# When GpSimd asks for an expert's rows: ahead of the scatters of results, or behind their landing

## The chip, the core and the metric

The kernel runs on one core of one Trainium2 chip. The metric is the device time of one launch in microseconds. The kernel before takes 1613.18 us, the median of 3 runs (1612.21 to 1613.86).

## The reference

One block of a residual encoder over 512 tokens of width 1024, with 16 meta tokens ahead of them, in float32. A convolution branch and an mLSTM branch read one normalised stream and are merged through an output projection. Then comes the part that this change touches, a mixture of 32 experts of which each token takes 4:

```python
logits = xt @ router_w + router_b
top_val, top_idx = lax.top_k(logits, 4)
gates = softmax(top_val)
...
hcat = xb @ w1[e] + b1[e]                      # 1024 -> 2048, the rows xb of expert e
h_glu, h_lin = split(hcat, 2)
act = h_glu * sigmoid(1.702 * h_glu) * (h_lin + 1.0)    # both halves clamped at 7 before
y = act @ w2[e] + b2[e]                        # 1024 -> 1024
...
out = einsum('nk,nkd->nd', gates, ys[dest])    # each token's 4 results, weighted
```

A last normalisation follows, and the meta tokens are dropped.

## The kernel before

The first third of the time is the two branches and the router; then the experts run one after the other. Each engine has its own program, and the programs meet only at semaphores.

An expert has up to 96 rows (slots), in three groups of 32 (TG = 3). Its weights are 12 chunks of 1 MB: 8 of the first layer, 4 of the second. They stand in a ring of 12 buffers, so SP asks for a chunk of the next expert as soon as TensorE has used up that buffer (`load_block`, issues at L480 for the first layer and L484 for the second).

TensorE (`expert`, L1595) multiplies the first layer for all three groups (`hidden`, L1601), then the second layer of group 0 (`second(0)`, L1630). Then it turns the next expert's rows: `x_transposes(n + 1)` (L1588) waits until these have landed in `xs` (`xs_in`) and for VectorE's transposed activations, and transposes `xs` into PSUM. Its end counts `xs_used` up, and ScalarE copies the turned rows out. Then come `second(1)` and `second(2)`.

VectorE adds the second bias to each group's result and writes it to `y_out` (L2109, counted by `y_made`). Before it overwrites `y_out` in the next expert it waits for the step counter `idx_step` (L2102).

GpSimd moves the rows, by indirect DMAs that its own queue issues. `xs` is one buffer, so the rows of expert n + 2 can be asked for only when expert n + 1's have been turned, in the middle of expert n. Per expert n the order is: copy the row numbers for the scatters (`row_now`, L749); wait for `xs_used`; `gather` (L699): copy the token numbers (L701), wait for the copy, a small addition on `carrier` (L690) that counts `idx_step`, and the indirect read of up to 96 rows of 4 KB into `xs` (L695). Then, for each of the three groups: wait for `y_made`, a carrier addition, and an indirect write of 128 rows of 1 KB to `y_rows` (L761). Then it waits until all three writes have landed (`y_stored`, L765) and makes one more carrier addition (L766), which is what frees `y_out`. An index out of range moves no row; that fills the unused slots, and the gathers past the last expert move no rows at all.

The last expert stands outside the loop: its results stay on the core and go to the output sums through TensorE. Expert 30's `y_stored` lets SP load the 8 MB of results (`load_results`, L546) that VectorE sums (L2156) at the end.

`idx_step` counts every copy and carrier addition of GpSimd, seven per expert (IDX = 4 + TG), so each wait on it names a position in GpSimd's order.

Of the kernel before, what the change touches and what calls it, by code (L numbers as in the profile page):

```python
# [108 lines left out]
def hybrid_block(nc, x, meta_tokens, norm_mix_g, w_in, b_in, conv_dw_w, conv_dw_b, conv_ln_g, conv_ln_b,  # L109
# [3 lines left out]
    with ctx:  # L113
        def sem(name):
            return ctx.enter_context(nc.semaphore(name))
# [252 lines left out]
        xs_in, xs_used, xT_made, idx_step = sem("xs_in"), sem("xs_used"), sem("xT_made"), sem("idx_step")  # L368
# [42 lines left out]
        IDX = 4 + TG  # L411
# [160 lines left out]
        def _(pool):  # L572
# [115 lines left out]
            def carry_wait(i):  # L688

                nc.gpsimd.tensor_tensor(carrier[:, 1 + i:2 + i], carrier[:, 0:1], carrier[:, 0:1], ALU.add).then_inc(idx_step, 1)  # L690

            def request_rows():

                carry_wait(0)
                pool.indirect_dma_start(out=xs, out_offset=None, in_=u2_dram,  # L695
                                        in_offset=bass.IndirectOffsetOnAxis(ap=token_now, axis=0),
                                        bounds_check=last_token, oob_is_err=False).then_inc(xs_in, 16)

            def gather(n, copied):  # L699

                nc.gpsimd.tensor_copy(token_now, token_of[:, bass.ds(n, 1)]).then_inc(idx_step, 1)  # L701
                pool.wait_ge(idx_step, copied)
                request_rows()
# [40 lines left out]
            with pool.Fori(0, passes) as q:  # L744

                def rows_of_expert(e):

                    n = q * NE + e
                    nc.gpsimd.tensor_copy(row_now, row_of[:, :, bass.ds(n, 1)].rearrange("p t o -> p (t o)")).then_inc(idx_step, 1)  # L749

                    pool.wait_ge(xs_used, n + 2)
                    gather(n + 2, n * IDX + 4)
                    return n

                with pool.Fori(0, NE - 1) as e:
                    n = rows_of_expert(e)
                    for t in range(TG):

                        pool.wait_ge(y_made, n * TG + (t + 2))
                        carry_wait(1 + t)  # L760
                        pool.indirect_dma_start(out=y_dram, out_offset=bass.IndirectOffsetOnAxis(ap=row_now[:, t:t + 1], axis=0),  # L761
                                                in_=y_out[:, t], in_offset=None, bounds_check=last_row,
                                                oob_is_err=False).then_inc(y_stored, 16)

                    pool.wait_ge(y_stored, (q * (NE - 1) + e + 1) * (16 * TG))  # L765
                    carry_wait(1 + TG)  # L766

                n = rows_of_expert(NE - 1)
                for t in range(TG):
                    pool.wait_ge(y_made, n * TG + (t + 2))  # L770
                    carry_wait(1 + t)
                carry_wait(1 + TG)
# [913 lines left out]
        def _(dve):  # L1686
# [377 lines left out]
            with dve.Fori(0, passes) as q:  # L2064
# [94 lines left out]
                def add_products(m):  # L2159

                    i, first_bank = TILE_ORDER[m], 4 if m % 2 else 0
                    dve.wait_ge(last_mm, q * LAST_MMS + (2 + m))
                    dve.wait_ge(sum_step, q * STEPS_OF_SUM + (3 + SEL_STEPS + max(c for c, (j, _) in enumerate(SUMS) if j == i)))
                    rows = h_res[:, i].rearrange("p (g n) -> p g n", g=CG)
                    nc.vector.tensor_tensor(rows, rows, banks[:, first_bank:first_bank + CG, 0:GRP], ALU.add).then_inc(summed, 1)
# [41 lines left out]
```

## Time and profile before

| what | value |
|---|---|
| median of 3 runs | 1613.18 us |
| the profiled execution, its own time | 1609.97 us |
| its span, first to last instruction | 1608.2 us |
| TensorE matmul busy | 1576.0 us, 98% of the span |
| VectorE, ScalarE, GpSimd busy | 44%, 19%, 27% |
| share of TensorE in the chain of waits | 93% |
| memory traffic | 492.32 MB, 306 GB/s over the span |
| granted TensorE clock | 0.994 of full |

The chain of waits follows the work that ended last back to what released it; a stretch in which it holds one engine alone is bound by that engine. The busy share of TensorE says less, since matmuls overlap. The timelines show single instructions in order of time with the idle time before each and what ended it. For a DMA the timeline's duration is that of its issue; the landing is in other views. The software queue (q0) holds what GpSimd issues, q1 what SP issues. The expert part spans 546 to 1585 us, some 32.3 us per expert; experts are counted from 0.

### The profile page before, as it was taken

What the parts mean: (1) busy time and instruction counts of PE and PEld (TensorE: products, weight loads), DVE (VectorE), ACT (ScalarE), POOL (GpSimd) and SP (SyncE); (2) the same over time, 40 slices, a digit from 0 to 9 for tenths busy, and PEclk for the clock granted to TensorE, in tenths of its full rate; (3) what the DMA queues carried; (4) which work ended last, traced back from release to release, by engine and by line L of the source; (5) the groups of instructions that cost most, each with busy time, mean ns of one, the idle gap of its engine ahead of it and who ended that gap; (6) DMA issues with size and microseconds to landing.
All of it is one profiled execution on the core that took longest, in us unless ns stands there. A gap on an engine that the chain in (4) does not pass through costs nothing.

```text
span 1608.2 us, 38334 instructions
## 1 busy us (share of the span) xinstructions
PE 1576.0 (98%) x16202; PEld 1170.8 (73%) x16202; DVE 708.9 (44%) x1441; ACT 311.4 (19%) x472; POOL 434.2 (27%) x509
## 2 busy tenths in 40 slices
PE   7999999999999899999999999999999999999997
PEld 6998988887889456766676777675676666677644
DVE  4799898026152434323432343234323432343248
ACT  5333134256122211000100010001100110011002
POOL 7334334362433631111121112111211121112113
PEclk9999999999999999999999999999999999999999
DMA  7553242320275399999999999999999999999995
GB/s 216 157 184 106 80 144 92 105 79 27 88 305 200 127 378 413 402 414 412 411 394 411 407 411 395 410 406 407 394 409 407 406 396 410 409 410 397 408 406 211
DMA packets 130772, 492.32 MB, mean 306 GB/s; under 512 B 15434, under 2 KB 73282, under 8 KB 81060
## 3 DMA queue, kind: packets, MB, share of 16 engines
q1 hardware_dynamic: 111924, 463.83, 73.5%
q0 software_dynamic: 9168, 16.78, 3.3%
q10 hardware_dynamic: 9632, 11.03, 2.1%
q8 instruction: 35, 0.57, 0.2%
q14 instruction: 13, 0.11, 0.0%
HBM read 475.53 MB, written 24.87 MB: 311 GB/s over the span
## 4 chain that ended last, share of the span: by engine, by line
PE 93%; POOL 1%; DVE 1%; ACT 1%; SPq 1%; another core or an unknown queue 1%; issue 1%; DMA 1%; POOLq 0%; DVEq 0%; ACTq 0%
PE banks L1601 41%; PE banks L1129 27%; PE banks L1630 21%; PE banks L1588 2%; DMA stage<-in_w_in_dram 1%; SPq L457 0%; PE banks L1488 0%; POOL h_res L782 0%; DVE h_res L2156 0%; PE banks L1361 0%; POOL w_lo L622 0%; POOL w_lo L631 0%; POOL small L609 0%; PE banks L1262 0%
## 5 line engine op out<-in xcount | busy, mean ns | idle before, releaser
L1601 PE MATMUL banks<-w_ring,xT 128*32 128x512 f32 x6144 | 679.7, 593 | 5.7 <-ACT xT L1083 5.0
L1601 PEld LDWEIGHTS banks<-w_ring,xT 128*32 128x32 f32 x6144 | 404.4, 110 | 256.7 <-issue 107.9
L1630 PE MATMUL banks<-w_ring,actT 128*32 128x256 f32 x6144 | 366.5, 380 | 0.1
L1630 PEld LDWEIGHTS banks<-w_ring,actT 128*32 128x32 f32 x6144 | 271.6, 110 | 80.0 <-issue 9.9
L2081 DVE TENSOR_TENSOR hid<-banks,bias_now 128x512 f32<-128x512 f32 x96 | 63.9, 666 | 473.3 <-PE banks L1601 473.3
L631 POOL TENSOR_TENSOR w_lo<-stage,w_hi 128x2048 fp32r<-128x2048 f32 x38 | 175.3, 4612 | 258.1 <-ACT w_hi L827 258.1
L1098 ACT ACTIVATE sig<-hid 128x256 f32<-128x256 f32 x96 | 40.0, 417 | 843.5 <-DVE hid L2082 843.5
L1129 PE MATMUL banks<-u_hi,w_hi 128*128 128x264 f32 (+1 forms) x528 | 176.8, 335 | 0.9 <-POOL w_lo L622 0.9
L1129 PE MATMUL banks<-u_hi,w_lo 128*128 128x264 f32 (+1 forms) x528 | 175.1, 332 | 0.0
L1129 PE MATMUL banks<-u_lo,w_hi 128*128 128x264 f32 (+1 forms) x528 | 174.7, 331 | 0.0
L701 POOL COPY token_now<-token_of 96x1 int32 x32 | 5.9, 183 | 543.9 <-PE banks L1588 543.9
L1771 DVE SCALAR_TENSOR_TENSOR banks<-conv_in,taps,banks 128x512 f32<-128x512 f32 x224 | 151.0, 747 | 0.1
L2109 DVE TENSOR_TENSOR y_out<-banks,bias_now 128x256 f32<-128x256 f32 x96 | 40.7, 424 | 177.2 <-PE banks L1630 168.3
L1129 PEld LDWEIGHTS banks<-u_hi,w_hi 128*128 128x128 f32 x528 | 99.6, 189 | 11.0 <-POOL w_lo L622 1.1
L1129 PEld LDWEIGHTS banks<-u_lo,w_hi 128*128 128x128 f32 x528 | 99.6, 189 | 10.1
L1129 PEld LDWEIGHTS banks<-u_hi,w_lo 128*128 128x128 f32 x528 | 99.6, 189 | 9.5 <-issue 0.2
L690 POOL TENSOR_TENSOR carrier<-carrier 1x1 f32<-1x1 f32 x161 | 30.5, 190 | 261.1 <-DMA y_rows<-y_out,row_now 153.5
L761 POOL DMA_INDIRECT y_rows<-y_out,row_now x93 | 93.3, 1003 | 15.2 <-issue 15.2
L827 ACT ACTIVATE w_hi<-stage 128x2048 fp32r<-128x2048 f32 x40 | 76.4, 1910 | 104.9 <-PE banks L1129 99.0
L2091 DVE TENSOR_TENSOR act_v<-hid,sig 128x256 f32<-128x256 f32 x96 | 60.6, 631 | 3.3
L2094 DVE STREAM_TRANSPOSE actT<-act_v 128x256 f32<-128x256 f32 x96 | 42.8, 445 | 3.3
L1105 ACT ACTIVATE xT<-banks 128x384 f32<-128x384 f32 x64 | 27.9, 488 | 77.4 <-PE banks L1588 77.4
(306 smaller groups left out, 1513.1 us busy)
## 6 DMA issues: line engine op xcount, KB each, us to landing
w_ring<-in_expert_w_dram SPq DMA_DIRECT2D x384, 1024.0 KB, 13.7
stage<-in_w_in_dram SPq DMA_DIRECT2D x20, 1024.0 KB, 5.3
stage<-in_w_in_dram SPq DMA_DIRECT2D x16, 512.0 KB, 5.8
y_rows<-empty_row ACTq DMA_DIRECT2D x8, 1024.0 KB, 4.9
y_in<-y_rows SPq DMA_DIRECT2D x4, 2048.0 KB, 16.8
stage<-in_conv_pw_w_dram SPq DMA_DIRECT2D x4, 1024.0 KB, 5.1
stage<-in_mlstm_out_w_dram SPq DMA_DIRECT2D x4, 1024.0 KB, 5.3
stage<-in_w_out_dram SPq DMA_DIRECT2D x4, 1024.0 KB, 5.2
```

The lines of the kernel that those rows point to most:

```text
L631: nc.gpsimd.tensor_tensor(w_lo[:, s], stage[:, s], w_hi[:, s].bitcast(F32), ALU.subtract).then_inc(w_lo_made[s], 1)
L761: pool.indirect_dma_start(out=y_dram, out_offset=bass.IndirectOffsetOnAxis(ap=row_now[:, t:t + 1], axis=0), in_=y_out[:, t], in_offset=Non ...
L827: nc.scalar.activation(w_hi[:, s], stage[:, s], ACT.Copy).then_inc(w_hi_made[s], 1)
L1098: nc.scalar.activation(sig[:, t], hid[:, t, 0:GRP], ACT.Sigmoid, scale=ALPHA).then_inc(sig_made, 1)
L1129: last = nc.tensor.matmul(dst, l, r, start=(k == 0 and n == 0), stop=(k == KT - 1 and n == 2))
L1601: last = nc.tensor.matmul(banks[32 * g:32 * (g + 1), t].rearrange("p (c j) -> p c j", j=64), xT[:, k, 32 * t:32 * (t + 1)], units, start=k ...
L1630: last = nc.tensor.matmul(banks[32 * g:32 * (g + 1), 3 + t, 0:GRP], actT[:, t, k], w2_ring[k // 2][:, k % 2, GRP * g:GRP * (g + 1)], start ...
L1771: nc.vector.scalar_tensor_tensor(out=to, in0=src, scalar=taps[:, ct, w:w + 1], in1=acc, op0=ALU.mult, op1=ALU.add).then_inc(conv_step, 1)
L2081: own(nc.vector.tensor_tensor(hid[:, t], banks[:, t], bias1, ALU.add))
L2091: own(nc.vector.tensor_tensor(act_v[:, t].rearrange("p (c q j) -> p c j q", q=2, j=32), lin.rearrange("p (c j q) -> p c j q", q=2, j=32), ...
L2094: nc.vector.transpose(actT[:, t].rearrange("p k s -> p (k s)"), act_v[:, t]).then_inc(actT_made, 1)
L2109: nc.vector.tensor_tensor(y_out[:, t], banks[:, 3 + t, 0:GRP], bias2, ALU.add).then_inc(y_made, 1)
```

## The change

GpSimd's copy of the row numbers stays first in the iteration, with a wait of its own that it is done. The copy of the token numbers and the gather of expert n + 2's rows move from between that copy and the first scatter to the end of the iteration, behind the wait for the landing of the three scatters and the carrier addition that follows it. The position that the gather's wait names changes with it, from the fourth to the eighth. The number of instructions that count `idx_step` stays the same; VectorE's wait for position n * IDX + 2 now names the gather's carrier addition, the last of an iteration. For the last expert, outside the loop, the order stays as it was.

```diff
--- before.py
+++ after.py
@@ -747,13 +747,11 @@
 
                     n = q * NE + e
                     nc.gpsimd.tensor_copy(row_now, row_of[:, :, bass.ds(n, 1)].rearrange("p t o -> p (t o)")).then_inc(idx_step, 1)
-
-                    pool.wait_ge(xs_used, n + 2)
-                    gather(n + 2, n * IDX + 4)
                     return n
 
                 with pool.Fori(0, NE - 1) as e:
                     n = rows_of_expert(e)
+                    pool.wait_ge(idx_step, n * IDX + 3)
                     for t in range(TG):
 
                         pool.wait_ge(y_made, n * TG + (t + 2))
@@ -764,8 +762,12 @@
 
                     pool.wait_ge(y_stored, (q * (NE - 1) + e + 1) * (16 * TG))
                     carry_wait(1 + TG)
+                    pool.wait_ge(xs_used, n + 2)
+                    gather(n + 2, n * IDX + 8)
 
                 n = rows_of_expert(NE - 1)
+                pool.wait_ge(xs_used, n + 2)
+                gather(n + 2, n * IDX + 4)
                 for t in range(TG):
                     pool.wait_ge(y_made, n * TG + (t + 2))
                     carry_wait(1 + t)
```

## Rows read from the trace of the kernel before

**Rows 1.** The chain of waits, experts 1 and 29: start us, us, what.
```profile
607.20 0.81 PE banks L1588 x8
...
1486.82 20.46 PE banks L1601 x189
1507.28 3.60 PE banks L1630 x63
1510.88 0.81 PE banks L1588 x8
1511.69 7.21 PE banks L1630 x126
```

**Rows 2.** The timeline of TensorE's weight loads, expert 18: one turn of rows.
```profile
1155.80 0.69 PEld L1588 LDWEIGHTS banks<-ident,xs 96*128 96x128 f32 x8 [0.41 <-DVE actT L2094]
```

**Rows 3.** The timeline of GpSimd, expert 17: [idle before <-releaser].
```profile
1124.55 0.18 POOL L701 COPY token_now<-token_of 96x1 int32 x1 [17.84 <-PE banks L1588]
...
1125.36 1.01 POOL L695 DMA_INDIRECT xs<-u_rows,token_now  x1 [0.37 <-issue]
1126.40 0.18 POOL L690 TENSOR_TENSOR carrier<-carrier 1x1 f32<-1x1 f32 x1
1126.74 1.03 POOL L761 DMA_INDIRECT y_rows<-y_out,row_now  x1 [0.16 <-issue]
1128.91 0.18 POOL L690 TENSOR_TENSOR carrier<-carrier 1x1 f32<-1x1 f32 x1 [1.14 <-DVE y_out L2109]
...
1138.49 0.18 POOL L690 TENSOR_TENSOR carrier<-carrier 1x1 f32<-1x1 f32 x1 [4.80 <-DMA y_rows<-y_out,row_now]
1138.88 0.18 POOL L749 COPY row_now<-row_of 128x3 int32 x1 [0.21 <-issue]
```

**Rows 4.** The timeline of VectorE, expert 17: the first y_out.
```profile
1123.85 0.43 DVE L2109 TENSOR_TENSOR y_out<-banks,bias_now 128x256 f32<-128x256 f32 x1
```

**Rows 5.** The timeline of GpSimd: first gather, and the end of expert 0.
```profile
546.69 1.03 POOL L695 DMA_INDIRECT xs<-u_rows,token_now  x1 [0.54 <-issue]
...
593.34 0.18 POOL L690 TENSOR_TENSOR carrier<-carrier 1x1 f32<-1x1 f32 x1 [6.05 <-DMA y_rows<-y_out,row_now]
```

**Rows 6.** DMA by queue, 550 to 551: packets, MB, share of 16 engines.
```profile
q0 software_dynamic: 52, 0.01, 6.3%
```

**Rows 7.** L484's chunks of experts 5 and 29, from issue to landing.
```profile
DMA to landing us min/median/max: 9.6/11.6/13.2
...
DMA to landing us min/median/max: 14.1/16.1/17.7
```

**Rows 8.** The timeline of SP's queue: the issues of those chunks, expert 29.
```profile
1516.68 2.92 SPq L484 DMA_DIRECT2D w_ring<-in_expert_w_dram  x4
```

**Rows 9.** DMA by queue over one expert, 1131.63 to 1163.88.
```profile
q0 software_dynamic: 252, 0.49, 4.8%
```

**Rows 10.** DMA by queue, 1129 to 1133, then 1549 to 1553 (expert 30).
```profile
q1 hardware_dynamic: 118, 0.84, 68.7%
q0 software_dynamic: 141, 0.32, 26.1%
...
q1 hardware_dynamic: 180, 1.31, 93.0%
q0 software_dynamic: 91, 0.00, 1.4%
```

**Rows 11.** The timeline of GpSimd, expert 30: its gather, its scatters' landing.
```profile
1547.79 1.01 POOL L695 DMA_INDIRECT xs<-u_rows,token_now  x1 [3.20 <-issue]
...
1559.29 0.18 POOL L690 TENSOR_TENSOR carrier<-carrier 1x1 f32<-1x1 f32 x1 [5.14 <-DMA y_rows<-y_out,row_now]
```

**Rows 12.** The timeline of TensorE, expert 31: its turn of rows.
```profile
1576.36 0.88 PE L1588 MATMUL banks<-ident,xs 96*128 96x96 f32 x8
```

**Rows 13.** DMA issues, 1569 to 1572: xcount, KB each, us to landing.
```profile
y_in<-y_rows SPq DMA_DIRECT2D x1, 2048.0 KB, 15.9
```

**Rows 14.** The timeline of VectorE at the end: sums of the last tiles.
```profile
1591.68 3.79 DVE L2156 SCALAR_TENSOR_TENSOR h_res<-y_in,gate_now,h_res 128x1024 f32<-128x1024 f32 x3
```

## Prediction, made before the result was known

> **What bounds the kernel now.** Read the chain of waits first, in the stretch of the 32 experts. One expert is four TensorE pieces end to end: 20.46 us of first-layer products (L1601), 3.60 us of second-layer products (L1630) for slot group 0, 0.81 us in which the next expert's rows are turned (L1588), 7.21 us of second-layer products for groups 1 and 2 [rows 1]. They touch, 32.08 us from 1486.82 to 1518.90, and from the turn at 607.20 to that at 1510.88, 28 experts, the period is 32.27 us. The chain holds nothing but TensorE there. No row transfer, scatter or GpSimd instruction is on it. Even the turn, the one place where TensorE needs the rows that GpSimd asks for, waits for something else: VectorE's transpose of the activations, for 0.41 us [rows 2]. So the change can act only if it makes something late that is now early. The two things to measure are how early the rows come and how early the weights come, since both share the DMA engines.
>
> **The change, part by part.** All times are of expert 17 unless another is named.
>
> *What is moved.* The token copy, the carrier addition and the gather leave their place ahead of the scatters. From the start of the copy at 1124.55 to the start of the gather is 0.81 us, and the gather's own instruction is 1.01 us [rows 3]. GpSimd is idle for most of an expert, so the 1.85 us cost nothing there; the same instructions run later.
>
> *What becomes earlier.* Scatter 0 starts at 1126.74 because the gather stands before it [rows 3]; its data was ready when y_out for t = 0 was written, 1123.85 + 0.43 = 1124.28 [rows 4]. With the 0.34 us from a carrier addition to its scatter (1126.40 to 1126.74) it starts near 1124.7, 2.0 us sooner. Scatter 1 already waits 1.14 us for VectorE [rows 3], and scatter 2 waits for the same engine later still, so neither moves. The landing of all three is set by scatter 2 and stays at 1138.49. What is late next in the scatters is therefore y_out for t = 2, as before. Gain: nothing.
>
> *What becomes later.* The gather now follows the landing. 1138.49 plus 0.39 us to the next instruction (the row copy at 1138.88 stands there today) plus 0.81 us gives 1139.69, against 1125.36 today: 14.3 us later [rows 3]. Then it has to land. No row gives the landing of a steady gather. From below: the very first gather, alone on the engines and with all 96 rows, was issued at 546.69 [rows 5], and in the microsecond that ends at 551 its queue has all but run out, 0.01 MB [rows 6]: 4.3 us. From above: scatter 2 landed 4.80 us after GpSimd had issued it, under the full weight stream [rows 3], 5.8 us with its issue; a gather moves three scatters' worth of bytes, so I allow 9 us. I take 7 us, nearest to the loaded row. The rows are then in xs at 1146.7 (1144.0 to 1148.7). TensorE wants them at 1155.80 [rows 2]. Slack 9.1 us, at least 7.1. Cost: nothing.
>
> The Trainium skill gives another price (DMA: Bandwidth & Descriptors, section Anatomy of one DMA): about 2.0 us and the bytes over 436 GB/s for a DMA that GpSimd issues. By it a gather of 0.25 MB would land in an estimated 2.6 us, and the slack would be 13.5 us. No row here is that short; the sum goes by the rows.
>
> *What is added.* One wait of GpSimd for its own row copy, ahead of scatter 0. Behind it on GpSimd stand the three scatters, and for those only SP's final loads and VectorE's next y_out wait. It is worth at most the 0.39 us between two dependent instructions [rows 3], while scatter 0 gained 2.0 us. VectorE's permission to overwrite y_out (the step counter) now also comes after the gather's carrier addition, near 1139.5 instead of 1138.7; VectorE next writes y_out after the turn at 1155.80 [rows 2]. Cost: nothing.
>
> *The first expert.* GpSimd enters the loop late there and lands its scatters at 593.34 [rows 5]. The gather would start at 594.5 and land by 601.5 (603.5 at the upper bound); the turn is at 607.20 [rows 1]. Slack 5.7 us, at least 3.7. This is the tightest turn, and it holds.
>
> *The end.* Expert 30's scatters land at 1559.29 [rows 11]; its gather asks for a row set that doesn't exist but TensorE waits for its semaphore at 1576.36 [rows 12]. Issued at 1560.5 and landed by 1567.5, it has 8.9 us of slack. Ahead of that gather GpSimd today stands 3.20 us for no reason that the profile shows [rows 11]; if this stays with the gather, 5.7 us are left. If it moves to scatter 2 instead, the final loads begin 3.2 us later. The last of these is issued before 1572 and lands 15.9 us later, by 1587.9 [rows 13]; the tile that needs it is summed no sooner than 1591.68 [rows 14]. That cover is 3.8 us, so this costs nothing either.
>
> *The weight stream.* The last four chunks of each expert (L484) land in 9.6 to 13.2 us at expert 5 and in 14.1 to 17.7 us at expert 29 [rows 7]. The backlog grows by some 0.19 us per expert (4.5 over 24), so the DMA engines have nothing to give away. At expert 29 the four issues fill 1516.68 to 1519.60 [rows 8], the last one at about 1519.3, landing at 1537.0. It is wanted at the seventh of eight steps of the next expert's group 0, which starts one period after 1507.28 [rows 1], that is 1539.55 + 0.75 x 3.60 = 1542.2. Slack 5.2 us at the worst expert. Now the gather's bytes move from the time of scatter 0 and 1 to the middle of the full stream. An expert's software queue carries 0.49 MB [rows 9], half of it the gather: 0.25 MB. What its move costs the stream is shown by no row; the bounds: in 1129 to 1133, with gather and scatters, the weights got 0.84 MB beside 0.32 MB of the software queue; in 1549 to 1553, the same phase of expert 30 but with no rows to move, they got 1.31 MB [rows 10]. So 0.32 MB there took 0.47 MB from the weights, 1.5 bytes for a byte. At best the gather costs one for one in its new place, and the stream gains 0.5 x 0.25 MB = 0.12 MB, at 0.33 MB per us (1.31 over 4 us) 0.4 us per expert. At worst the old place gives nothing back and 0.25 MB are lost anew: 0.76 us per expert. I take zero, since the bytes are the same. A gain here buys nothing, because TensorE isn't waiting.
>
> **Sum.** Nothing on the path: 0.0 us on the profiled 1609.97 us (a span of 1608.2 and 1.8 around it). The median of the runs shown is 1613.18, 3.2 us above that one; the forecast is put on the median: 1613.2 us.
>
> **The rivals.**
>
> *The weights run out (slower).* Place: the second-layer chunks of the late experts. If the gather's new place adds x us of work per expert to a stream that is already full, 29 experts add 29x, and the stall begins where that passes 5.2 us: from x = 0.18. At x = 0.76 it is 22.0 - 5.2 = 16.8 us: 1630.0. For it: the growing landing time. Against it: the bytes aren't new, and the mixed stretch is the one in which they were dear. Chance 0.07.
> The Trainium skill has the rule behind it (DMA: Bandwidth & Descriptors, section Issuing engines are not separate DMA queues): DMAs run on the same 16 engines and interleave, whichever engine started them. By that rule alone the move is neutral for a stream that is full all the time, and costs only if the engines had idle time in the old place; the trace agrees so far that weights slow down wherever the software queue is active.
>
> *The rows come late (slower).* If a gather under load landed like a weight chunk issued at the same time, it would have 1155.80 - 1139.69 = 16.1 us. The slowest chunk (13.2 us at expert 5, 17.7 at 29, rising evenly between) needs more from expert 20 on [rows 7]; a mean excess of 0.8 us over 9 experts is 7 us: 1620.2. Against it: scatters in the same queue under the same load land in 4.80 us. Chance 0.04.
>
> *The runs hide a stall that the profile doesn't (faster).* The unprofiled runs are 3.2 us longer. If that is TensorE waiting for weights in the last experts, and the stream gains the 0.4 us of the best bound, all of it returns: 1610.0. Against it: the profiled execution shows no such wait. Chance 0.05.
>
> That the change doesn't move the gather can't be: the landing it now waits for is that of scatter 2, whose data TensorE makes after the turn in every expert.
>
> **Chances and range.** No change by the sum 0.84, which is the chance of within 0.2%. Slower by more than 0.2% 0.11 (0.07 and 0.04), faster 0.05 (0.2%, 3.2 us, is about what a measurement of this kernel can tell from no change). The range is 1611.0 to 1617.0: the forecast with the spread of the runs (1612.21 to 1613.86), two thirds of the faster case, and the slower cases as long as x stays under some 0.3 us. It leaves out the far parts of these, under 0.2 together.
>
> **What would show it.** In the changed profile: the gather near 14 us later within each expert and scatter 0 near 2 us earlier; the turn L1588 still released by VectorE's transpose and not by DMA; the pieces of the chain unchanged, 32.3 us per expert; landing times of L484's chunks at expert 29 near 17.7 us, at most 20. The prediction is wrong if the turn waits for a DMA, or if L1630 or L1601 wait for weights in the late experts, or if the last sums wait for their loads.

## The result, and the profile after

The changed kernel takes 1603.29 us (median of 5 runs, 1603.03 to 1606.55) against 1613.3 us for the kernel before in the same comparison: a ratio of 0.9943, 95% interval 0.9932 to 0.9954. Two later comparisons, on two chips, gave 1603.6 against 1610.21 us (0.9959, 0.9945 to 0.9973) and 1605.25 against 1609.73 us (0.9971, 0.9960 to 0.9983). It was faster each time, by 4.5 to 10 us (0.3 to 0.6%), and each interval stays below 1; predicted was no change, 1613.2 us, and a range that begins at 1611.0. The profiled execution after is 1605.26 us, its span 1603.5 us, 4.7 us below the span before.

In the loop over experts, lines of TensorE, VectorE and ScalarE are two further on in the changed kernel (L1601 is L1603, L1630 is L1632, L1588 is L1590) and the scatter's L761 is L759.

GpSimd's timeline for expert 17 after the change (start us, duration us, then in brackets the idle time before and what ended it) answers to [rows 3] (lines marked ... are left out):
```profile
1119.97 1.04 POOL L759 DMA_INDIRECT y_rows<-y_out,row_now  x1 [0.15 <-issue]
...
1124.15 0.98 POOL L759 DMA_INDIRECT y_rows<-y_out,row_now  x1 [0.16 <-issue]
...
1127.60 0.99 POOL L759 DMA_INDIRECT y_rows<-y_out,row_now  x1 [0.16 <-issue]
1133.25 0.18 POOL L690 TENSOR_TENSOR carrier<-carrier 1x1 f32<-1x1 f32 x1 [4.66 <-DMA y_rows<-y_out,row_now]
...
1134.21 1.01 POOL L695 DMA_INDIRECT xs<-u_rows,token_now  x1 [0.37 <-issue]
```
The move itself is as predicted. Measured from the turn of rows (1118.76 here, 1123.51 before), the gather starts at 15.45 us instead of 1.85, and scatter 0 at 1.21 instead of 3.23; scatters 1 and 2 start 0.3 us earlier, at 5.39 and 8.84.

What was not predicted is on TensorE. Its timeline over the same expert:
```profile
1118.76 0.88 PE L1590 MATMUL banks<-ident,xs 96*128 96x96 f32 x8
1119.56 7.11 PE L1632 MATMUL banks<-w_ring,actT 128*32 128x256 f32 x128
1126.49 20.78 PE L1603 MATMUL banks<-w_ring,xT 128*32 128x512 f32 x192
1147.09 3.64 PE L1632 MATMUL banks<-w_ring,actT 128*32 128x256 f32 x64
1150.66 0.88 PE L1590 MATMUL banks<-ident,xs 96*128 96x96 f32 x8
```
From turn to turn (L1590 to L1590) is 31.90 us. In the chain the period before was 32.27 us [rows 1]. The weight loads show where the difference begins. First the loads of the kernel before, the same expert, in which a row is an unbroken run of loads:
```profile
1123.50 0.70 PEld L1588 LDWEIGHTS banks<-ident,xs 96*128 96x128 f32 x8 [0.41 <-DVE actT L2094]
1124.31 3.59 PEld L1630 LDWEIGHTS banks<-w_ring,actT 128*32 128x32 f32 x67
1128.13 2.98 PEld L1630 LDWEIGHTS banks<-w_ring,actT 128*32 128x32 f32 x59 [0.23 <-issue]
...
1131.25 2.83 PEld L1601 LDWEIGHTS banks<-w_ring,xT 128*32 128x32 f32 x28
```
and after the change:
```profile
1118.75 0.69 PEld L1590 LDWEIGHTS banks<-ident,xs 96*128 96x128 f32 x8 [0.41 <-DVE actT L2096]
1119.56 6.63 PEld L1632 LDWEIGHTS banks<-w_ring,actT 128*32 128x32 f32 x128
1126.28 0.34 PEld L1603 LDWEIGHTS banks<-w_ring,xT 128*32 128x32 f32 x8
1126.92 0.13 PEld L1603 LDWEIGHTS banks<-w_ring,xT 128*32 128x32 f32 x4 [0.30 <-issue]
1127.35 0.13 PEld L1603 LDWEIGHTS banks<-w_ring,xT 128*32 128x32 f32 x4 [0.30 <-issue]
```
Before, the loads of slot groups 1 and 2 break off after 67 of 128, at 1127.90, 4.4 us after the turn, for 0.23 us that no row explains ("issue"). The program splits the array into four groups of 32 columns, with a load each, and from there these are out of step: first-layer loads begin among second-layer ones, and run on as a smear (2.83 us without a gap, up to where this view ends). After, the 128 loads are one run of 6.63 us and the first layer goes in bursts of four loads at once, 0.13 us on and 0.30 us off. Windows of 0.2 us from 4.0 us after the turn on, before and then after (length, busy time, loads in brackets, granted clock, DMA share, GB/s; in so short a window a share can come out above 1):
```profile
1127.51:1127.71 0.20, 0.13 (x3) 1.00 1.18 492
1127.71:1127.91 0.20, 0.11 (x1) 1.00 0.79 328
1127.91:1128.11 0.20, 0.00 (x0) 1.00 1.17 492
```
```profile
1122.76:1122.96 0.20, 0.13 (x4) 1.00 0.89 369
1122.96:1123.16 0.20, 0.12 (x4) 1.00 1.08 451
1123.16:1123.36 0.20, 0.11 (x6) 1.00 1.18 492
```
Before, the loads thin out already at 4.0 us, in the last 0.3 us of scatter 0's instruction, which ends at 1127.77 [rows 3]. The page shows the lost step too: where four loads run at one time, the busy time of the same 6144 loads is half. Before, then after (over the stretch from 540 us on):
```profile
L1601 PEld LDWEIGHTS banks<-w_ring,xT 128*32 128x32 f32 x6144 | 404.4, 110 | 256.7 <-issue 107.9
```
```profile
L1603 PEld LDWEIGHTS banks<-w_ring,xT 128*32 128x32 f32 x6144 | 202.6, 110 | 452.3 <-issue 447.1
```

Now the later experts. Turns of rows of the changed kernel, experts 1, 22 and 30, then of the kernel before, experts 22 and 30:
```profile
608.25 0.88 PE L1590 MATMUL banks<-ident,xs 96*128 96x96 f32 x8
...
1278.59 0.88 PE L1590 MATMUL banks<-ident,xs 96*128 96x96 f32 x8
...
1538.69 0.88 PE L1590 MATMUL banks<-ident,xs 96*128 96x96 f32 x8
```
```profile
1284.89 0.88 PE L1588 MATMUL banks<-ident,xs 96*128 96x96 f32 x8
...
1543.10 0.88 PE L1588 MATMUL banks<-ident,xs 96*128 96x96 f32 x8
```
At expert 1 the changed kernel is 1.1 us behind (607.13 before). At expert 22 it is 6.30 us ahead, a gain of 7.42 us over 21 experts, 0.35 each. Then it loses: 32.51 us per expert from 22 to 30 (260.10 / 8) against 32.28. The chain of the changed kernel says why:
```profile
1279.47 7.09 PE banks L1632 x128
...
1286.71 23.37 DMA w_ring<-in_expert_w_dram
...
1310.12 1.07 PE banks L1632 x16
```
Now a weight chunk stands in the chain: it lands 23.37 us after its issue, and the last 16 loads of slot group 0 wait for it, for 0.90 us. It is the last of the expert's four L484 chunks, the only one of them whose landing the view gives after the change (of three before). In the next expert too it lands in 23.4 us, against 17.7 at expert 29 before [rows 7]:
```profile
DMA to landing us min/median/max: 23.4/23.4/23.4
```
So the whole is: TensorE gained 0.35 us per expert until it had caught up with the weights, and from there the weights set the pace. Of the gain, 4.41 us are left at the turn of expert 30, and 4.7 us in the span.

### The profile page after: what moved, and what is told of

It is laid out like the page before. It is cut to its first block, busy times and chain, and to the rows that moved or that the text cites. A ratio compares the mean times of both kernels' runs of the same rounds, so it can differ in the third digit from the quotient of the medians.

```text
span 1603.5 us, 38365 instructions
## 1 busy us (share of the span) xinstructions
PE 1566.3 (98%) x16202; PEld 899.5 (56%) x16202; DVE 710.3 (44%) x1441; ACT 311.3 (19%) x472; POOL 431.0 (27%) x509
## 4 chain that ended last, share of the span: by engine, by line
PE 80%; DMA 14%; POOL 1%; ACT 1%; issue 1%; SPq 1%; another core or an unknown queue 1%; DVE 1%; DVEq 0%; POOLq 0%; ACTq 0%
PE banks L1603 30%; PE banks L1131 27%; PE banks L1632 19%; DMA w_ring<-in_expert_w_dram 12%; PE banks L1590 2%; DMA y_in<-y_rows 1%; DMA stage<-in_w_in_dram 1%; PE banks L1673 0%; SPq L457 0%; DVE h_res L2158 0%; PE banks L1363 0%; PE banks L1490 0%; DMA y_rows<-y_out,row_now 0%; PE banks L1667 0%
## 5 line engine op out<-in xcount | busy, mean ns | idle before, releaser
L1603 PE MATMUL banks<-w_ring,xT 128*32 128x512 f32 x6144 | 669.5, 593 | 5.3 <-ACT xT L1085 4.3
L1603 PEld LDWEIGHTS banks<-w_ring,xT 128*32 128x32 f32 x6144 | 202.6, 110 | 452.3 <-issue 447.1
L1632 PE MATMUL banks<-w_ring,actT 128*32 128x256 f32 x6144 | 346.8, 380 | 3.2 <-DMA w_ring<-in_expert_w_dram 3.1
L1632 PEld LDWEIGHTS banks<-w_ring,actT 128*32 128x32 f32 x6144 | 196.7, 110 | 148.7 <-issue 18.8
L759 POOL DMA_INDIRECT y_rows<-y_out,row_now x93 | 93.4, 1004 | 17.0 <-issue 17.0
L2091 DVE SCALAR_TENSOR_TENSOR hid<-hid 128x256 f32<-128x256 f32 x96 | 40.8, 425 | 3.3
```

The costliest lines, as they stand in the source:

```text
L1603: last = nc.tensor.matmul(banks[32 * g:32 * (g + 1), t].rearrange("p (c j) -> p c j", j=64), xT[:, k, 32 * t:32 * (t + 1)], units, start=k ...
L1632: last = nc.tensor.matmul(banks[32 * g:32 * (g + 1), 3 + t, 0:GRP], actT[:, t, k], w2_ring[k // 2][:, k % 2, GRP * g:GRP * (g + 1)], start ...
L2091: own(nc.vector.scalar_tensor_tensor(out=lin, in0=lin, scalar=1.0, in1=hid[:, t, 0:GRP], op0=ALU.add, op1=ALU.mult))
```

## The experiments

All kernels ran beside the kernel before on the same chip; "period" is from turn to turn, read from TensorE's timeline. Where no median is named, a time is that of one execution, and the kernel before alone went from 1608.61 to 1613.19 us in these; the readings rest on the period, which stays within some 0.1 us over 20 experts and more of one trace, but for single ones.

**Is it TensorE or the weights?** Both orders with half of every second-layer chunk not loaded from expert 1 on; the products run as before, on what stood in the buffer:
```diff
+ part = slice(0, 2) if isinstance(e, int) else slice(0, 1)
- sp.dma_start(w2_ring[m], src).then_inc(ring_in[c], 16)
+ sp.dma_start(w2_ring[m][:, part], src[:, part]).then_inc(ring_in[c], 16)
```
The order before:


> The order of before, but from expert 1 on SP loads only half of each second-layer chunk, so 2 MB less of weights per expert (the second halves stay those of expert 0 and are multiplied all the same: this part of the computation is wrong). Theory T (TensorE itself runs slower with the gather in its old place, the weights being no limit there): the period stays at 32.27 us and the time at that of before. Theory W (before was already held back by weights): the period falls towards 31.9 us.


The order after:


> The order of after with the same halved second-layer loads (this part of the computation is wrong). Theory T with a limit by weights from expert 21 on: now the period is 31.91 us for all 31 turns, so the kernel is 31 x 0.36 = 11 us faster than the same with the order of before, and the 32.54 us of the late experts are gone. Theory W or another late wait: the late experts stay at 32.5 us.


Turns of the first, then of the second, experts 1 and 30:
```profile
607.16 0.88 PE L1589 MATMUL banks<-ident,xs 96*128 96x96 f32 x8
...
1542.87 0.88 PE L1589 MATMUL banks<-ident,xs 96*128 96x96 f32 x8
```
```profile
605.85 0.88 PE L1591 MATMUL banks<-ident,xs 96*128 96x96 f32 x8
...
1531.14 0.88 PE L1591 MATMUL banks<-ident,xs 96*128 96x96 f32 x8
```
Over 29 experts that is 32.27 us each against 31.91, with weights in plenty for both. The times are 1610.28 and 1597.14 us (before: 1608.61). TensorE itself is slower in the order before. Without a weight limit the change takes 10.4 us off these 29 experts (13 us between the two times).

**Is it the gather?** The gather put between the scatters of the changed order, behind scatter 0, then behind scatter 1:
```diff
+ if t == 0:   # second run: t == 1
+     pool.wait_ge(xs_used, n + 2)
+     gather(n + 2, ...)
```


> The gather stands between scatter 0 and scatter 1. Theory G (it is the gather that costs TensorE 0.36 us per expert when it starts during the second-layer products of groups 1 and 2): the period stays near 32.27 us. Theory S (it is scatter 0, pushed towards the boundary of groups 1 and 2): scatter 0 is early here, so the period is 31.91 us.

> The gather stands between scatter 1 and scatter 2, so it runs from about 7.0 to 8.0 us behind the turn, across TensorE's boundary at 7.85 us. Theory B: about 32.27 us. Theory G: 31.91 us, since it isn't in the old place ahead of scatter 0.


Measured: period 31.91 us until the weights bind, both times; 1602.76 us (before: 1608.61) and 1604.81 us (before: 1610.45). A gather in the middle of the second layer, at 2.83 us after the turn, or across the step to the next first layer, from 7.01 to 8.01 us, does no harm. Both start 1.6 us after the scatter ahead of them.

**Is it the scatters' place?** Scatter 0 made to wait for the second result, in the order before and after; then, in the order before, all scatters for the third:
```diff
- pool.wait_ge(y_made, n * TG + (t + 2))
+ pool.wait_ge(y_made, n * TG + (max(t, 1) + 2))   # third run: max(t, 2)
```


> The gather in its old place, ahead of the scatters; scatter 0 also waits for the second group's results, so that both start after the boundary of groups 1 and 2. Theory G: the period stays at 32.27 us, since the gather is where it was. Theory S: 31.91 us, since no scatter is near the boundary.

> The order of after, gather behind the landing, but scatter 0 waits for the second group's results, so that scatters 0 and 1 go out back to back and end near the boundary between TensorE's second-layer and next first-layer products. Theory B (any indirect DMA of GpSimd whose instruction runs into one of TensorE's boundaries costs it about 0.36 us per expert; which DMA it is doesn't matter): the period is about 32.27 us although the gather is gone from there. Theory G (the gather in the old place): 31.91 us.

> The gather stays in its old place, 1.9 to 2.9 us behind the turn; all three scatters wait for the third group's results and so run from about 8.8 us on, clear of the boundaries at 4.33 and 7.85 us. Theory B: 31.91 us until the weights become the limit. Theory G: 32.27 us.


The first two kept the long period, 32.2 to 32.3 us but for the first and last expert of the loop and one other: 1610.02 us (before: 1608.61) and 1609.15 us (before: 1610.45). Scatters 0 and 1 now ran directly behind each other, from 5.40 and 6.79 us, and TensorE's loads thin out from 7.5 us on, before the second one ends at 7.78. The gather wasn't near them in the order after, so it isn't needed for the loss. The third had the short period: 31.91 us, 1601.31 us (before: 1610.45), with the gather in its old place, and the scatters from 8.85 us on.

**A gather that moves nothing,** in the old place of the changed order:
```diff
+ carry_wait(2 + TG)
+ pool.indirect_dma_start(out=xs, ..., in_offset=bass.IndirectOffsetOnAxis(ap=token_of[:, PASSES * NE:PASSES * NE + 1], axis=0), ...)
```


> The order of after, with a second gather in the old place that moves no row (all its indices are out of range) and so pushes scatter 0 back to its old time, 3.25 to 4.28 us behind the turn. Theory B: about 32.27 us, as before, with no row moved there. Theory G by its rows (their reads or their landing in xs disturb TensorE): 31.91 us.


1604.91 us (before: 1610.45), and a period of 32.06 to 32.13 us in all but two experts until the weights bind, which is between what either theory said: scatter 0 ran behind it from 2.69 to 3.72 us, and TensorE's loads thin out from 3.56 us on. So the gather has to move no row for it. The trace of before agrees: from the turn to the end of the break (1123.5 to 1128.2) the DMA engines carried SP's weights and nothing else, no row of gather or scatter and no instructions:
```profile
q1 hardware_dynamic: 273, 1.97, 101.0%
```
The run with the empty gather shows what came late. TensorE's sequencer (PEldq here), which hands the loads out, works ahead of them: the number that slot group 2's wait asks for is computed at 3.0 us after the turn in the changed kernel, while that group's loads begin near 4.1 us, half way through the run of 128. With the empty gather it is computed at 4.1 us (the changed kernel with the turn at 1118.76, then the run with the turn at 1022.53):
```profile
L1627 PEldq ALU_OP  x1: 32/32/32, 1121.8 to 1121.8; - x1
```
```profile
L1634 PEldq ALU_OP  x1: 32/32/32, 1026.6 to 1026.6; - x1
```
So its lead of some 1.1 us was gone about when the loads thinned out. That points to loads that were handed out late, not to loads that waited for their data; what held the sequencer up, no view shows.

**Edge or pair?** Two theories were left: a scatter that ends just as TensorE steps to the next slot group or layer (4.33 and 7.85 us after the turn: 0.81 us of turning rows, and half or all of 7.04 us), or a scatter directly behind another indirect DMA. Scatter 0 was moved with small operations of GpSimd ahead of it (five to seven), alone in the changed order or behind the gather in the order before; the last two runs have one ahead of scatter 0, and three ahead of the gather. Such an edit, cut short:
```diff
+ nc.gpsimd.tensor_tensor(empty_row[0:1, 0:1], carrier[:, 0:1], carrier[:, 0:1], ALU.add).then_inc(idx_step, 1)
+ nc.gpsimd.tensor_scalar(token_part, token_of, -1.5, 0.25, ALU.add, ALU.mult).then_inc(idx_step, 1)
  ...
  carry_wait(1 + t)
```


> The changed order with the first scatter held back on GpSimd by about 2 us of small arithmetic of its own (five additions of one value or of a table, no DMA), so that it runs alone from about 3.2 to 4.3 us after an expert's turn, where it ran in the kernel before, but with no gather ahead of it. Theory 'edge' (a scatter's instruction that runs up to TensorE's step from the second group of columns to the third, 4.33 us after the turn, breaks TensorE's lockstep): the period per expert is back at 32.2 to 32.3 us, the pieces of the second layer at 7.2 us, the time at 1608 to 1613 us. Theory 'back to back' (it takes a second indirect DMA right behind another while TensorE is in the second layer): the period stays at 31.90 us until the weights run short near expert 21, the pieces at 7.04 us, the time at 1602 to 1606 us. A period between, as 32.1, would say that the place alone does part of it.

> The changed order with the first scatter held by 0.15 to 0.2 us more than in the run before (one more small addition), so that it ends at about 4.2 to 4.3 us after the turn instead of 4.06, with no indirect DMA ahead of it: the place at which it ends in the kernel before. Theory 'edge' (what counts is that a scatter ends within 0.1 us of TensorE's step to the next group of columns at 4.33 us): 32.2 to 32.3 us per expert, second-layer loads broken, 1607 to 1612 us. Theory 'pair' (a scatter directly behind another indirect DMA, at some phases): 31.90 us until the weights run short, 1602 to 1606 us.

> The same with one operation less than in the run with the scatter at 3.0 to 4.1 us, so that it ends at about 3.7 us, alone: where the scatter behind the empty gather ended, and where TensorE's loads stalled from 3.6 us on in that run. Theory 'edge': 31.90 us. Theory 'pair': 31.90 us. Only if the moment itself matters (some phase of TensorE's stream, whatever is ahead of the scatter) the period is 32.0 to 32.2 us again.

> The order before with the first scatter held back by about 1.2 us of small arithmetic on GpSimd (four additions), so that the gather stays at 1.9 to 2.9 us after the turn and the scatter runs from about 4.4 to 5.4 us, across TensorE's step to the third group of columns and not up to it; the second scatter follows at about 5.8 us. Theory 'edge': the period falls to 31.9 us, the time to 1602 to 1606 us. Theory 'back to back', and any theory by which scatters in the second layer's 7.85 us cost as such: the period stays at 32.2 to 32.3 us, the time at 1608 to 1612 us.

> The order before with one small addition (0.15 to 0.2 us) between the gather and the first scatter, so that the scatter ends at about 4.45 us, past TensorE's step at 4.33, and starts 1.55 us after the gather instead of 1.38. Theory 'edge': 31.9 to 32.0 us per expert, as the scatter's end is past the step. Theory 'pair': 32.25 us still, unless the 0.2 us of room are enough.

> The order before with about 0.6 us of small arithmetic ahead of the gather, so that gather and first scatter keep their spacing of 1.38 us but run from about 2.5 and 3.9 us after the turn, the scatter ending at about 4.9 us, away from both steps. Theory 'edge': 31.90 us, 1602 to 1606 us. Theory 'pair': 32.1 to 32.3 us, with the stall in TensorE's loads moved along with the scatter to about 4.8 us, 1607 to 1612 us.

The first three, with the scatter alone and ended at 4.06, 4.21 and 3.61 us after the turn, have a period of 31.91 us each until the weights bind; 1604.67, 1605.75 and 1605.1 us (before: 1610.21, 1613.19 and 1613.19). The scatter of the second of these and the loads around it (turn at 1023.43):
```profile
1026.54 1.10 POOL L768 DMA_INDIRECT y_rows<-y_out,row_now  x1 [0.17 <-issue]
```
```profile
1024.24 6.63 PEld L1643 LDWEIGHTS banks<-w_ring,actT 128*32 128x32 f32 x128
```
The loads run through, though the scatter ends within 0.12 us of the step at 4.33 us. In the order before, with 1.3 us between the gather's end and scatter 0 the period is 31.91 us and the time 1602.12 us (before: 1610.21). With one small addition between them it stays at 32.30 to 32.37 us in nearly all experts, 1614.38 us (before: 1613.19). With the pair moved later as it is, it is 32.10 to 32.18 us in nearly all, 1608.66 us (before: 1613.19), and the break moves along: scatter 0 ran from 3.61 to 4.65 us, and TensorE's loads thin out from 4.5 us on, away from both steps. That is what the pair theory had said, and the edge theory falls. The pair with one addition, GpSimd and then TensorE's loads (turn at 1029.93):
```profile
1031.78 1.01 POOL L695 DMA_INDIRECT xs<-u_rows,token_now  x1 [0.37 <-issue]
...
1033.31 1.03 POOL L763 DMA_INDIRECT y_rows<-y_out,row_now  x1 [0.16 <-issue]
```
```profile
1030.73 3.60 PEld L1633 LDWEIGHTS banks<-w_ring,actT 128*32 128x32 f32 x68
1034.59 2.97 PEld L1633 LDWEIGHTS banks<-w_ring,actT 128*32 128x32 f32 x58 [0.26 <-issue]
```
The loads break at 1034.33, as the scatter's instruction ends (1034.34). And the loose pair, from the timed run of it below (turn at 1115.98):
```profile
1117.84 1.03 POOL L695 DMA_INDIRECT xs<-u_rows,token_now  x1 [0.37 <-issue]
...
1120.16 1.05 POOL L767 DMA_INDIRECT y_rows<-y_out,row_now  x1 [0.16 <-issue]
...
1121.58 0.99 POOL L767 DMA_INDIRECT y_rows<-y_out,row_now  x1 [0.16 <-issue]
```
```profile
1116.79 6.63 PEld L1638 LDWEIGHTS banks<-w_ring,actT 128*32 128x32 f32 x128
```

All runs together, in starts after the turn (us, worked out from the timelines of one expert near 1000 to 1120 us):

| kernel | gather | scatters 0, 1, 2 | loads thin out from | period |
|---|---|---|---|---|
| before | 1.85 | 3.23, 5.73, 9.19 | 4.0 | 32.27 |
| one addition between | 1.85 | 3.38, 5.76, 9.22 | 4.0 | 32.34 |
| pair later | 2.18 | 3.61, 5.99, 9.08 | 4.5 | 32.15 |
| empty gather first | (1.30) | 2.69, 5.56, 9.01 | 3.6 | 32.10 |
| before, scatter 0 late | 1.86 | 5.40, 6.79, 9.19 | 7.5 | 32.27 |
| after, scatter 0 late | last | 5.39, 6.79, 9.20 | 7.5 | 32.28 |
| after | 15.45 | 1.21, 5.39, 8.84 | none | 31.91 |
| after, scatter 0 held, three times | last | 2.51 to 3.11, 5.39, 8.85 | none | 31.91 |
| gather behind scatter 0 | 2.83 | 1.20, 5.39, 8.85 | none | 31.91 |
| gather behind scatter 1 | 7.01 | 1.20, 5.39, 9.24 | none | 31.91 |
| before, all scatters late | 1.86 | 8.85, 10.25, 11.61 | none | 31.91 |
| before, scatter 0 held 1.2 us | 1.85 | 4.17, 5.60, 8.84 | none | 31.91 |

Every kernel with a long period has a scatter that starts 1.38 to 1.53 us after another indirect DMA and ends while TensorE is in the second layer, and TensorE's loads thin out 0.1 to 0.4 us before that scatter's instruction ends (at 4.26, 4.41, 4.65, 3.72, 7.78 and 7.78 us, in the order of the table). No kernel without such a pair has one. But the pair isn't enough: behind the second layer it does nothing (all scatters late), and in the last row scatter 1 follows scatter 0 by 1.42 us in the second layer and TensorE runs on. A gather behind a scatter does nothing either, but none was tried closer than 1.6 us. What makes the difference in the last row stays open, and so does what holds TensorE's sequencer up.

**Does an order beat the changed kernel?** The two quickest, timed:


> The changed kernel again, timed on one chip with the two others of this call: 9 to 10 us less than the kernel before, as in its first times (1603 us against 1613 us).

> The order before, gather first, with all three scatters waiting for the last result (as in the run with all scatters late), timed: if that run's 1601.3 us stands, it is as fast as the changed kernel or up to 2 us faster, since the rows for the expert after next are asked for 13 us earlier and the scatters leave TensorE's second layer alone. If gather and scatters cost nothing but what they do to TensorE's lockstep, the two are the same within 1 us.

> The order before with the first scatter held by 1.2 us, timed beside the changed kernel on one chip, as its single time of 1602.1 us was the lowest of those that keep all the work. If the pair of gather and scatter is the whole difference, and the weights bind both from about expert 21 on, the two are within 1 us of each other, 6 to 10 us below the kernel before; if asking for the rows early helps beside that, this one is 1 to 3 us below the changed kernel.

> The changed kernel on the same chip: 6 to 10 us below the kernel before, as in its two earlier comparisons.


The first two shared a chip: 1603.6 and 1603.36 us against 1610.21, ratios 0.9959 and 0.9961 (0.9947 to 0.9976), the same. The changed kernel's gain was less than expected both times, 6.6 us for 9 to 10 and 4.5 us for 6 to 10. The last two shared another: scatter 0 held 1602.33 us, the changed kernel 1605.25, against 1609.73; ratios 0.9956 (0.9939 to 0.9972) and 0.9971 (0.9960 to 0.9983). With scatter 0 held the time is 2.9 us below the changed kernel's, but the intervals overlap, and the kernel with all scatters late, whose gather is as early, was no quicker. That an early gather is worth something by itself isn't shown.

## Why the prediction was wrong

The step that failed is "*What becomes earlier*", with its "Gain: nothing", and beneath it the sentence that GpSimd's 1.85 us "cost nothing there". Scatter 0 did start 2.0 us sooner, as worked out, and nothing waited for it; but its old place, tight behind the gather, put TensorE's column groups out of step in every expert but expert 0. The first break costs about 0.2 us, and the staggered loads make the next group 0 of the second layer 3.60 us [rows 1] instead of 3.45. The term of the sum "0.0 us" for TensorE should have been 0.35 us per expert.

The trace of before showed it, and it was passed over. Its chain has one expert with the pieces that all have after the change until the weights bind, expert 0:
```profile
576.01 7.04 PE banks L1630 x128
583.06 20.68 PE banks L1601 x192
603.74 3.45 PE banks L1630 x64
```
GpSimd was late there, and scatter 0 ended behind the second layer, at 583.69:
```profile
582.66 1.03 POOL L761 DMA_INDIRECT y_rows<-y_out,row_now  x1 [0.17 <-issue]
```
7.04 and 3.45 us stand in the chain, against 7.21 and 3.60 at expert 29 [rows 1], and 7.2 and 3.6 in the others. Of pieces with the same line and nearly the same count, the longer ones needed a reason. So did a gap in the prediction's reading: its four pieces make 32.08 us, its period is 32.27. Between them lies a bit of the first layer ahead of the last second-layer products, which expert 0 and the changed kernel don't have:
```profile
1518.89 0.20 PE banks L1601
```
The prediction took the pieces as TensorE's own speed, and from this that the change "can act only if it makes something late".

The second mistake is "A gain here buys nothing, because TensorE isn't waiting". It held for the weights; but their slack of 5.2 us at the worst expert, which the prediction worked out as a guard against loss, is also what TensorE could gain before the weights bind: 4.41 us at expert 30, 4.7 in the span. The weights' own pace was in it too: 32.27 us and 0.19 us more backlog for each expert is 32.46 us, and the changed kernel's late experts take 32.51. The Trainium skill's rule that DMAs of all issuing engines share the same engines (DMA: Bandwidth & Descriptors, section Issuing engines are not separate DMA queues), by which the gather's move is neutral for the stream, agrees with these two numbers.

Right were these: the gather 13.6 us later (14.3 predicted) and in time at every expert, the turn still released by VectorE's transpose after 0.41 us until the weights bind, and scatter 2's landing as the thing that sets the gather. Wrong beside the period: the landing of L484's last chunk, "at most 20", is 23.4 us, and L1632 does wait for weights in late experts. Of the rivals, the weights did run out, not because the stream was slower but because TensorE was quicker.

Open is why the first comparison gained 10.0 us and the span 4.7. The median before moved between the comparisons from 1613.3 to 1609.7 us, and in the profiled executions of all these kernels the first-layer products of expert 0 begin anywhere from 544.6 to 548.3 us. What lies ahead of the experts may carry a part of it; no run shows how much.

## What to carry to other kernels

Where a bottleneck engine is "never waiting", compare its own pieces of equal line and count first: a quicker one anywhere in the trace is a sign that something costs the others. Here it was an engine on no path. When a change speeds up the engine that sets the pace, its gain ends where the next stream's slack is used up, so that slack is the size to work out for a gain as much as for a loss.

## What the runs showed of the hardware

Two indirect DMAs of GpSimd, 1.38 to 1.53 us apart from start to start, could break TensorE's stream of weight loads for about 0.2 us with no wait in the trace, in the kernel before ahead of any row that they moved, and even when the first of them moved none; one such pair (4.17 and 5.60 us after the turn) did not. A single scatter never did, started at 1.21, 2.51, 2.96, 3.11 or 5.39 us after the turn. Four column groups in step load at once, with 0.13 us of load time per 0.43 us; out of step they cost 0.35 us per expert (1.1%) at a granted clock that stayed at 0.99 or more of the full 2.4 GHz (0.993 to 0.998 over the profiled executions, 0.995 or 0.996 in most orders with either period).
